# Scan stage of a hybrid decoder step: the rounded half of each weight tile is made on ScalarE at the end of its group, and weights are loaded one group further ahead

### What is the reference?

```python
u = rmsnorm(x, norm_w)
proj = u @ w_in                      # one wide projection, 1024 -> 14368 columns
# ... its column ranges feed three branches: short convolution, SSD scan, memory attention
seg = cs[:, :, :, None] - cs[:, :, None, :]
lmat = jnp.exp(jnp.where(mask, seg, -jnp.inf))
scores = jnp.einsum('bclgn,bcsgn->bclsg', cf, bf)
y_diag = jnp.einsum('bclsgh,bcsghp->bclghp', scores[..., None] * lmat, xdt)
st = jnp.einsum('bclgn,bclghp->bcghpn', bf, xdt * decay[..., None])
h = tot[..., None, None] * h + s     # state carried from chunk to chunk (8 chunks of 128 tokens, 4 groups)
y = gated_rmsnorm(y_diag + y_off + d_skip * xs, z)
```

### What was edited?

On SP, `load_w` for the tile of group g becomes that of group g+2, with the first two tiles loaded ahead of the loop and none in the last two steps. On POOL, `split_w` (`whi`, then `wlo`) becomes `low_w` (`wlo` alone, once `w_high` says that `whi` is there). On ACT, each group ends with `high_w` for the tile of group g+2, and the first two are made ahead of the first group.

```diff
-            with sp.Fori(0, NCH) as c:
+            def load_group(c, last=False):
                 for g in range(GROUPS):
                     b, u = g % 2, c * 2 + g // 2
-                    load_w(sp, main_tile(c, g), cols_of(MAIN[g], c))
+                    if not (last and g >= 2):
+                        c2, g2 = c if g < 2 else c + 1, (g + 2) % GROUPS
+                        load_w(sp, main_tile(c2, g2), cols_of(MAIN[g2], c2))
                     sp.wait_ge(summed[b], u + OPEN)
...
+            for m in range(2):
+                load_w(sp, main_tile(0, m), cols_of(MAIN[m], 0))
+            with sp.Fori(0, NCH - 1) as c:
+                load_group(c)
+            load_group(NCH - 1, True)
...
             with pool.Fori(0, NCH) as c:
                 for m in range(4):
-                    split_w(pool, main_tile(c, m))
+                    low_w(main_tile(c, m))
...
-            def act_group(c, g, first=False):
+            def act_group(c, g, first=False, nxt=True):
...
                 if not first:
                     scale_y(c if g else c - 1, (g - 1) % GROUPS)
+                if nxt:
+                    high_w(main_tile(c if g < 2 else c + 1, (g + 2) % GROUPS))
+            for m in range(2):
+                high_w(main_tile(0, m))
             for g in range(GROUPS):
                 act_group(0, g, g == 0)
-            with act.Fori(1, NCH) as c:
+            with act.Fori(1, NCH - 1) as c:
                 for g in range(GROUPS):
                     act_group(c, g)
+            for g in range(GROUPS):
+                act_group(NCH - 1, g, nxt=g < 2)
```

### What does the profiler show before the change?

One profiled execution on the slowest core, in us unless ns is written; L12 is line 12 of the kernel. 1 busy time (PEld: TensorE's weight loads), 2 busy tenths in 40 slices (PEclk: granted clock), 3 DMA queues, 4 the chain that ended last, 5 costly groups with the idle time before them and its releaser, 6 DMA issues.

```text
span 2141.8 us, 40632 instructions
## 1 busy us (share of the span) xinstructions
PE 2000.6 (93%) x13954; PEld 1911.0 (89%) x13954; DVE 1257.5 (59%) x2038; ACT 779.6 (36%) x1476; POOL 1022.6 (48%) x632
## 2 busy tenths in 40 slices
PE   3799999999999999896999999999979999999998
PEld 2799999999999999786888898889868999899986
DVE  6444544544543543594888888888862456765433
ACT  6344444444433333332555555555521111101021
POOL 4687887887877777272223122221222322333800
PEclk9999999999999999997999999999989999999999
DMA  4133333333322221345656564655585698643221
GB/s 130 52 114 98 110 105 99 108 104 102 98 66 62 69 62 46 107 125 192 207 151 208 161 199 153 208 169 175 183 260 160 188 299 240 224 167 136 87 99 70
DMA packets 343392, 299.46 MB, mean 140 GB/s; under 512 B 19415, under 2 KB 305735, under 8 KB 342273
## 3 DMA queue, kind: packets, MB, share of 16 engines
q1 hardware_dynamic: 268930, 201.14, 31.3%
q10 hardware_dynamic: 74410, 97.68, 13.4%
HBM read 222.50 MB, written 76.49 MB: 140 GB/s over the span
## 4 chain that ended last, share of the span: by engine, by line
PE 69%; DVE 14%; DMA 6%; issue 6%; ACT 2%; SPq 1%; ACTq 1%; POOL 0%; DVEq 0%; POOLq 0%
PE pm L1742 30%; PE acc L211 20%; PE acc L1742 8%; PE pm L1936 5%; DMA out_s_ssm<-arena 2%; DVE arena L1421 2%; DVE arena L1375 1%; PE pm L1866 1%; DVE arena L1467 1%; PE pm L1837 1%; DMA arena<-in_state_ssm 1%; PE pm L1883 1%; DVE arena L1420 1%; DVE arena L1464 1%; DVE ulo L1520 1%
## 5 line engine op out<-in xcount | busy, mean ns | idle before, releaser
L211 PE MATMUL acc<-uhi,whi 128*128 128x344 f32 x1560 | 523.9, 336 | 26.1 <-POOL wlo L204 21.7
L211 PE MATMUL acc<-ulo,whi 128*128 128x344 f32 x1560 | 505.0, 324 | 0.0
L211 PE MATMUL acc<-uhi,wlo 128*128 128x344 f32 x1560 | 504.9, 324 | 0.0
L202 POOL TENSOR_SCALAR whi<-raw 128x1024 fp32r<-128x1024 f32 x65 | 92.0, 1415 | 765.4 <-DMA raw<-in_w_in 436.7
L730 POOL TENSOR_TENSOR blo<-wraw,bhi 128x512 fp32r<-128x512 f32 x240 | 343.2, 1433 | 155.4 <-ACT bhi L835 155.4
L211 PEld LDWEIGHTS acc<-uhi,whi 128*128 128x128 f32 x1560 | 299.9, 192 | 36.1 <-issue 35.8
L211 PEld LDWEIGHTS acc<-uhi,wlo 128*128 128x128 f32 x1560 | 299.0, 192 | 7.0 <-issue 6.2
L211 PEld LDWEIGHTS acc<-ulo,whi 128*128 128x128 f32 x1560 | 299.2, 192 | 0.0
L1742 PE MATMUL pm<-slo,bhi 128*128 128x258 f32 x960 | 272.3, 284 | 0.0
L1742 PE MATMUL pm<-shi,bhi 128*128 128x258 f32 x960 | 271.9, 283 | 0.0
L1742 PE MATMUL pm<-shi,blo 128*128 128x258 f32 x960 | 271.8, 283 | 0.0
(11 more groups left out here) (310 smaller groups left out, 4179.7 us busy)
## 6 DMA issues: line engine op xcount, KB each, us to landing
wraw<-in_w_in SPq DMA_DIRECT2D x80, 512.0 KB, 4.7
raw<-in_w_in SPq DMA_DIRECT2D x33, 512.0 KB, 5.2
stage<-s_g SPq DMA_DIRECT2D x32, 516.0 KB, 4.0
arena<-s_cs SPq DMA_DIRECT2D x32, 512.0 KB, 5.1
s_g<-stage ACTq DMA_DIRECT2D x24, 516.0 KB, 2.8
s_xbc<-room ACTq DMA_DIRECT2D x24, 512.0 KB, 2.7
raw<-in_w_mem_kv SPq DMA_DIRECT2D x16, 512.0 KB, 3.8
arena<-s_xbc SPq DMA_DIRECT2D x32, 256.0 KB, 4.8
```

Source lines behind the costliest of these rows:

```text
L202: pool.tensor_scalar(whi[r][:], raw[r][:], 1.0, 0.0, ALU.mult, ALU.add).then_inc(w_high[r], 1)
L211: mm = pe.matmul(out, w[r][:, k, :], a[:, k, c0:c0 + n], start=k == 0 and s == 0, stop=k == KT - 1 and s == 2)
```

### How long did it take before?

| what | before |
|---|---|
| median of 3 runs (lowest to highest) | 2142.17 us (2139.3 to 2142.96) |
| the profiled execution's own time / span | 2143.95 / 2141.8 us |
| busy over the span: PE, DVE, ACT, POOL | 93%, 59%, 36%, 48% |
| stretch 1200 to 1300 us (scan): PE, DVE, ACT, POOL busy | 93.35, 85.42, 53.49, 26.45 of 100 us |
| granted PE clock in that stretch | 0.97 |
| chain that ended last, by engine | PE 69%, DVE 14% |
| `whi` on POOL (L202), 65 times: lowest / median / highest | 1044 / 1108 / 3847 ns |
| `wlo` on POOL (L204), 65 times | 2337 / 2714 / 5041 ns |
| `whi` of the stage before on ACT (L994), 16 times | 1044 / 1052 / 1064 ns |
| 48 products of one scan group at full clock, from 1200.95 to the transposes at 1208.57 | 7.6 us |

### What happened to the run time?

Run time went down by 1.0%.

The changed kernel takes 2119.99 us (median of 4 runs, 2115.46 to 2122.72) against 2141.52 us for the kernel before (2139.3 to 2142.96): 21.5 us less, a ratio of 0.9898 with a 95% interval of 0.9878 to 0.9919.

The account below looks back on a forecast made before the run. PE and DVE were taken to bound the scan in turn. Stops 14 us and clock 11 us, less 3 us at the start, gave 22 us saved and a forecast of 2120 us, range 2096 to 2146.

Parts of the forecast that it names:

- The main cause: Scan, even groups: two tiles split back to back on POOL over DVE's longest stretch; PE stops 13 times, 28.7 us in all.
- touching only SBUF: DVE operations that touch only SBUF last until the POOL operation beside them ends; line 1467 takes 2.27 us against 0.68 us.
- taking the `whi` pass off POOL: Removes a 1.1 to 1.8 us pass from POOL; on ACT about 1.05 us where ACT idles 5.34 us, nothing on the path.
- `wlo` to meet the scaling: One 2.7 us `wlo` pass a group meets DVE's line 1467, delays `h_added` about 2 us; PE waits up to 0.8 us.
- The stops: PE's waits in the scan for DVE's added state, 28.7 us, shrink by about half, 14 us.
- The clock: About two thirds of PE's clock loss of 1.1 us in 16 pairs of groups comes back, 11 us.
- The start: First group's inputs, now behind the first split, may cost 2 to 4 us once; counted as 3 us.
- The other side: Each `wlo` blocks line 1467 in all 32 groups: 3.8 us a pair against 2.9, about 2156 us; chance of slower 0.15.

### Why was the prediction right in its time and wrong in one of its reasons?

The forecast was 2120 us with a range of 2096 to 2146 us; the kernel took 2119.99 us. The nearness of the two is partly luck: the terms missed in both directions, and the four runs of the changed kernel alone spread over 7 us.

**The main cause held.** In the scan, PE stopped 13 times, 28.7 us in all, until DVE had added a group's state, because POOL split two weight tiles back to back over DVE's longest stretch. With POOL's passes cut to an eighth of their columns and nothing else changed, PE never stopped for the added state, the clock in the scan stayed at 1.00 and the kernel took 2091.55 us instead of 2142.83 us in the runs beside it. The change gained its 21.5 us by spreading the splits, one in each group: the stops fell to 17.2 us, none over 1.1 us, and the granted clock in the scan rose from 0.97 to 1.00.

Which DVE operations were held back before was not the same in every even group. In some, the second split fell on the scaling of the state, the step just ahead of the add that PE waits for, and made it 2.27 us long. In others the splits came earlier in DVE's order, the scaling took 0.68 us, and PE stopped all the same, for 2.02 us in this group of the kernel before:

```profile
1247.28 3.20 POOL L204 TENSOR_TENSOR wlo<-raw,whi 128x1024 fp32r<-128x1024 f32 x1
...
1248.19 3.38 DVE L1421 TENSOR_TENSOR arena<-arena 128x1024 f32<-128x1024 f32 x1
...
1253.95 0.68 DVE L1467 TENSOR_TENSOR arena<-arena 128x512 f32<-128x512 f32 x1
```

The Trainium skill states the rule behind this on the page "SBUF — State Buffer", section "Who interferes with whom": a DVE instruction with two SBUF inputs and a GpSimd instruction that reads SBUF exclude each other for the whole instruction, and a DVE instruction with at most one SBUF input (outside some faster modes) doesn't take part. The traces agree. Scaling the state, with both inputs in SBUF, took 2.92 us when a POOL pass began beside it, against 0.68 us without one. Adding sums from PSUM beside such a pass took 0.68 us. A reduction with one SBUF input took 1.22 us without a POOL pass, and as long beside two of them when the loads were further ahead and both halves on POOL. So the prediction drew the line too wide when it put the blocking down to touching only SBUF.

**The step that failed: what taking the `whi` pass off POOL is worth.** The prediction counted it as a gain and as free on ACT. It is free on ACT: with the `wlo` pass cut to an eighth and ACT's pass kept, the scan took 510.9 us, as short as in any run. But the pass sits at the end of ACT's group, so the `wlo` pass that follows starts just as DVE scales the state. The prediction did expect `wlo` to meet the scaling, and counted the stops that are left; what it missed is that the move to ACT brings them about, and that the earlier loads alone avoid them (0.4 us of stops). With the loads further ahead alone, and both halves left on POOL, the kernel took 2099.22 us: 43.6 us below its own runs of the kernel before (2142.83 us), and 21 us below the full change. POOL worked about as long as before there (122 us between 1000 and 1500 us, against 118 us), but its passes fell mostly where DVE would otherwise have waited for PE. With ACT's pass moved ahead of the scaling of the outputs, which starts `wlo` 2.6 us earlier in the group, the full change took 2097.93 us. So the half of the change that was seen as a helper gave back some 20 us, through its place and not through its work. By itself, without the earlier loads, it made the kernel slower, 2230.36 us, with PE waiting 76.4 us for its tiles.

**Why earlier loads pay.** Not as such: with POOL's passes cut to an eighth, the scan is as short with the loads where they were (511.0 us, against 512.4 us with earlier loads and full passes). Before, POOL waited 344.7 us between 1000 and 1500 us for weight tiles that SP loaded late and in pairs; between 965 and 1560 us SP's queue stood 200.9 us for the store of the single-token states, and the load of the next tile came behind that wait. With the tiles there in time, PE's release of the buffer starts each split, once in a group.

**The terms of the sum.** The stops were to fall by 14 us and fell by 11.5 us (28.7 to 17.2). The clock was to give back 11 us, counted as two thirds of 1.1 us in each of 16 pairs of groups. It fell behind eight of the 13 stops, cost an estimated 1.7 us each time, and no longer fell at all in the scan: 13.6 us, close to the 13.7 us that the 25.2 us of the scan leave beside the stops. The start was to cost 3 us and cost none on balance: PE did wait 1.4 us for the first group's inputs, but its first tile was ready 1.9 us earlier (980.7 instead of 982.6 us), and the first group's last products began at 1000.0 us in both traces. These terms come to 25.2 us in the two profiled executions, where 22 us were forecast; the medians differ by 21.5 us. The prediction said that the `wlo` pass would block the scaling of the state in odd groups too, with stops of up to 0.8 us in every group. There were 17 stops in 32 groups, of up to 1.1 us, 14 of them in even groups. In most odd groups the pass began after that operation had started (0.30 us after it in one of them), and blocked one that PE doesn't wait for.

**The other side**, a block in all 32 groups with two clock losses a pair and 2156 us, failed for the same reason (17 stops, not 32), and because the short stops left the clock at 1.00.

### What carries over to other kernels?

When GpSimd passes run beside a VectorE chain, ask on which VectorE instruction each pass falls before asking how much work it is: the same pass cost nothing in the scan where there was slack behind it and some 20 us when it met an operation on the way to the one that releases TensorE. A pass moved to another engine takes its place from that engine's order, and its followers move with it; a shift of 2.6 us decided between 2119.99 and 2097.93 us. And look at what stands ahead of a load in its queue: here the weight loads stood behind the store of another buffer, and though PE waited only 0.7 us for a tile in the scan, the late loads set when POOL's passes ran, and so what they blocked.

### What did the runs show of the hardware that was not expected?

Not every stop of PE lowers its clock, and none of the short ones did. In the kernel before, PE's timeline has a stop of 2.32 us:

```profile
1219.19 0.76 PE L1818 MATMUL pm<-ident,arena 128*128 128x128 f32 x4 [2.32 <-DVE arena L1471]
```

In the stretches of 2 us around and behind its end, the granted clock (third from the end) fell as far as 0.50, the lower of the two levels, 1.2 GHz:

```profile
1218.00:1220.00 2.00, 0.81 (x6) 0.84 (x7) 1.97 (x4) 0.00 (x0) 0.00 (x0) 0.89 0.33 129
1220.00:1222.00 2.00, 2.00 (x9) 2.00 (x9) 2.00 (x12) 1.58 (x3) 0.00 (x0) 0.50 0.00 0
1222.00:1224.00 2.00, 2.00 (x12) 2.00 (x11) 1.29 (x9) 1.97 (x4) 0.00 (x0) 0.76 0.00 0
1224.00:1226.00 2.00, 2.00 (x15) 2.00 (x14) 1.49 (x4) 1.99 (x4) 0.00 (x0) 1.00 0.00 0
```

The profile counts 9 operations of PE in the 2 us at 0.50 and 15 in the 2 us at 1.00. What the clock fell short of 1.00 in these stretches adds up to an estimated 1.7 us. But a stop of 2.31 us, two pairs of groups later, left the clock at 1.00:

```profile
1292.95 0.63 PE L1818 MATMUL pm<-ident,arena 128*128 128x128 f32 x4 [2.31 <-DVE arena L1471]
```

The stretch of 2 us behind it:

```profile
1294.00:1296.00 2.00, 2.00 (x15) 2.00 (x14) 1.92 (x12) 1.82 (x3) 0.00 (x0) 1.00 0.00 0
```

Of the 13 stops before, of 1.98 to 2.90 us, eight were followed by a lower clock and five were not, and a stop of 2.01 us stands on either side. So the length alone does not decide it in that range, and no run here shows what does. After the change, PE's timeline has a stop of 1.13 us in an even group:

```profile
1211.74 0.63 PE L1831 MATMUL pm<-ident,arena 128*128 128x128 f32 x4 [1.13 <-DVE arena L1484]
```

The stretch of 2 us behind it stayed at 1.00, that is 2.4 GHz:

```profile
1212.00:1214.00 2.00, 2.00 (x17) 2.00 (x16) 1.97 (x10) 1.03 (x3) 0.00 (x0) 1.00 1.10 328
```

It stayed there behind all 17 stops of up to 1.13 us. The two levels are those that the Trainium skill gives on the page "TensorE: Matmul & The Clock Gate", section "What's actually happening", and the trace shows both.
